# Cutting the attention phase's projection work into smaller tasks and issuing them in more steps of the attention loop

## Chip, cores and metric

The kernel runs on all 8 cores of one Trainium2 chip. Every core computes one batch element; no data passes between the cores. The time is that of the slowest core, in microseconds of device time, as the median of three runs.

## The reference, cut to what matters

The reference is a two-layer backbone. The change lies in the first layer, in its differential softmax attention: 4 heads, each with two query/key maps of width 64 and one value of width 128, over 2304 tokens (256 of a context prefix and 2048 latent ones). Queries, keys, values and a gate are projections of the normalised input; queries and keys get an RMS norm per 64 columns and a rotary embedding.

```
k_c = attn_heads(pc[1], qk_gain[1])
q_l = attn_heads(pl[0], qk_gain[0], rope) * q_scale
k_l = attn_heads(pl[1], qk_gain[1], rope)
...
s = jnp.einsum('bqhmd,bkhmd->bhmqk', q, k, preferred_element_type=jnp.float32)
p = jax.nn.softmax(s, axis=-1)
w = p[:, :, 0] - lam * p[:, :, 1]
return jnp.einsum('bhqk,bkhe->bqhe', w.astype(v.dtype), v)
...
y = jnp.concatenate([attn_out(o_al) * jax.nn.silu(pl[3]), hgrn_out(o_bl) * jax.nn.silu(pl[8])], axis=-1)
```

The other head group of the first layer (a gated linear recurrence) and the second layer (gMLP and short convolution) are not touched.

## The kernel before, in words

A small recorder (`Sched.op`) issues each instruction on its engine in the order in which the Python code calls it. It puts a semaphore wait ahead of an instruction for each buffer that another engine wrote or still reads. So the order of the calls is the order of each engine's queue, and an instruction that waits holds up all that stand behind it on its engine. A PSUM bank counts as written by whoever touches it, so two readers of one bank wait for each other.

The first layer runs in stages: modulation vectors, normalisation with transposes, the projection of attention head 0 by itself, the attention of heads 0 to 3, then the recurrence heads and the output projection.

**Attention of a head.** It has 4 blocks of 512 queries. A block has 36 steps, `u` = 0 to 35: 18 key tiles of 128, each for the two maps. A step (`emit_exp_pv`, L630 to L637) is an exponential on ScalarE (ACT) over a 128x512 score tile in PSUM (L634), then four matmuls on TensorE (PE) that multiply it by the values (L636, "PV" below), then the score matmul of step u+3 (L627). The scores use three PSUM banks and the exponentials four buffers, so ACT can be up to three steps ahead. At a block's end the scores of the next block's steps 0 to 2 are issued, VectorE (DVE) reads the sums out (`epilogue1`, L647 to L651), and only then PE may zero the three sum banks (L676) and go on. The row statistics of the output (`epilogue1b`, L660 to L664) are issued in step 3 of the next block: four rounds between DVE and ACT, in which two tiny ACT instructions (L661, L662) wait for a DVE one each time. The transposes of the output (`epilogue2`, L671, L672) follow in step 11.

**Projection tasks.** While head h attends, the projections of head h+1 are made by tasks, small closures that stand in one list (`proj_tasks`); the loop takes the next task from the list at every odd `u` (L692), behind that step's PV and score matmul. For queries and keys there is an item per 512 tokens (4 for queries, 4 for keys, and one of 256 context keys without rotation), and an item has five tasks:
- m1: 8 projection matmuls into a PSUM bank (L456).
- m2: ACT copies the bank to SBUF (L461), GpSimd (POOL) squares it (L462), DVE multiplies by the gain (L463).
- m3: two f32 matmuls, one that sums the squares (L469) and one that swaps the rotation partners (L473), into two banks.
- m4: ACT takes the logarithm of the sum (L477) and the exponential of it (L478), POOL and DVE make the two halves of the rotation (L482, L483).
- m5: POOL adds them (L487), DVE scales and writes the result (L493).

The values follow in 5 groups of four 128-token tiles, two tasks each: 32 matmuls (L521) and an ACT copy (L528). The gate follows in 4 groups of three tasks: 32 matmuls (L541); an ACT exponential and a DVE step (L546, L547); two ACT instructions and a DVE one (L552 to L554). That is 45 + 10 + 12 = 67 tasks for 72 odd steps of a head. Head 3 has no tasks. Head 0's own tasks run ahead of the attention, one behind the other with nothing between them, through five PSUM banks; during the attention the tasks share two banks (6 and 7).

## Time and profile before

| | us |
|---|---|
| median of 3 runs | 2436.36 (2433.37 to 2468.74) |
| the profiled execution's own time | 2434.83 |
| its span, slowest core (core 3) | 2433.2 |
| spans of the 8 cores | 2417.8 to 2433.2 |

The span runs from the first to the last instruction of the slowest core, and the profiled execution's time is 1.6 us more than it. Over the span PE is busy for 58%, ACT for 38%, DVE for 36% and POOL for 16%. A busy share says little about a stage, since the stages have different limits. PE's granted clock is a share of 2.4 GHz and is either 1.0 or 0.5 at a time; the mean over the span is 0.74.

### The profile page before, as it was taken

Reading aid. Unit: us, or ns where it says so; the run is one execution under the profiler, and the core shown is the slowest. Engines: PE = TensorE matmul, PEld = TensorE weight load, DVE = VectorE, ACT = ScalarE, POOL = GpSimd, SP = SyncE. Lnnn points to the kernel's source line nnn. Section 1 sums busy time; section 2 is a strip of 40 time slices with the busy share of each in tenths; the row PEclk is TensorE's granted clock in tenths of the full one; section 3 lists DMA queues with packets and bytes.
Section 4 is the critical chain, followed back from the end, with each engine's and each line's share of the span. In section 5 each row is a group of like instructions: output and inputs, shape, how many; then the busy total and the mean of one; then the engine's idle time right before and its main releaser. Section 6 shows DMA issues by size and latency. Waiting matters only on the chain.

```text
span 2433.2 us, 29731 instructions; the slowest of 8 cores (2417.8 to 2433.2 us)
## 1 busy us (share of the span) xinstructions
PE 1416.1 (58%) x9012; PEld 787.4 (32%) x9012; DVE 869.1 (36%) x2234; ACT 919.6 (38%) x1868; POOL 401.2 (16%) x419
## 2 busy tenths in 40 slices
PE   3513577767767767665246424542653376598769
PEld 0112244444444444432133213222322333343324
DVE  1114332222222221224353444334345545462343
ACT  1124336556656556536213502550253105332100
POOL 2110232212203210001210130013012101121220
PEclk7555689988988988777557755855676576699879
DMA  6642010010010020000200020001000055301213
GB/s 209 208 109 86 18 18 1 1 18 1 1 18 1 6 23 1 1 1 0 22 1 1 1 22 1 1 7 16 1 0 1 1 173 96 35 1 10 26 70 139
DMA packets 87236, 81.85 MB, mean 34 GB/s; under 512 B 64612, under 2 KB 68900, under 8 KB 86820
## 3 DMA queue, kind: packets, MB, share of 16 engines
q0 software_dynamic: 60512, 29.36, 8.3%
q1 hardware_dynamic: 26568, 50.59, 6.4%
q8 instruction: 76, 1.25, 0.2%
q14 instruction: 80, 0.66, 0.1%
HBM read 88.33 MB, written 8.39 MB: 40 GB/s over the span
## 4 chain that ended last, share of the span: by engine, by line
PE 36%; DVE 17%; DMA 15%; ACT 15%; issue 12%; POOL 4%; DVEq 1%; ACTq 1%; SPq 0%; POOLq 0%
PE psum L636 6%; PE psum L1014 5%; PE psum L627 4%; DMA arena<-ada_w 4%; DMA arena<-odd_w_in 4%; DVE arena L909 3%; PE psum L788 3%; DMA arena<-x 3%; PE psum L456 2%; ACT arena L634 2%; DMA arena<-even_w_in 2%; PE psum L1096 2%; POOL arena L862 2%; DVE arena L846 2%; PE psum L1161 2%
## 5 line engine op out<-in xcount | busy, mean ns | idle before, releaser
L634 ACT ACTIVATE arena<-psum 128x512 bf16<-128x512 f32 x576 | 300.2, 605 | 123.3 <-PE psum L627 123.1
L636 PE MATMUL psum<-arena 128*128 128x129 bf16 x2304 | 246.3, 234 | 113.5 <-ACT arena L634 110.8
L636 PEld LDWEIGHTS psum<-arena 128*128 128x128 bf16 x2304 | 171.3, 105 | 243.9 <-issue 228.8
L627 PE MATMUL psum<-arena 128*128 128x512 bf16 x576 | 237.9, 422 | 0.5 <-DVE arena L554 0.5
L872 PE MATMUL psum<-arena 128*64 128x128 bf16 x288 | 35.3, 294 | 223.3 <-DVE arena L864 174.1
L348 PE MATMUL psum<-arena 128*128 128x128 f32 x272 | 65.4, 421 | 142.3 <-DVE arena L346 133.9
L862 POOL TENSOR_TENSOR arena<-arena 128x512 f32<-128x512 f32 (+1 forms) x40 | 46.2, 1155 | 603.3 <-ACT arena L860 596.5
L1014 PE MATMUL psum<-arena 128*128 128x512 bf16 x512 | 120.0, 394 | 39.4 <-DVE arena L1004 39.4
L952 ACT COPY arena<-psum 64x512 f32<-64x512 f32 x32 | 18.5, 579 | 293.9 <-PE psum L950 293.9
L909 DVE SCALAR_TENSOR_TENSOR arena<-arena,psum 128x128 f32<-128x128 f32 x280 | 91.4, 346 | 90.2 <-POOL arena L890 63.2
L898 PE MATMUL psum<-arena 64*128 64x128 bf16 x288 | 40.1, 300 | 118.5 <-DVE arena L909 118.5
L872 PEld LDWEIGHTS psum<-arena 128*64 128x64 bf16 x288 | 27.2, 156 | 243.4 <-issue 243.4
L348 PEld LDWEIGHTS psum<-arena 128*128 128x128 f32 x272 | 53.3, 222 | 155.6 <-issue 155.6
L837 PE MATMUL psum<-arena 128*128 128x512 bf16 (+1 forms) x320 | 92.5, 452 | 0.0
L664 POOL TENSOR_TENSOR arena<-arena 128x128 bf16<-128x128 f32 x64 | 27.5, 429 | 367.0 <-DVE arena L663 365.1
L1096 PE MATMUL psum<-arena 128*128 128x512 bf16 x384 | 87.2, 385 | 0.0
L1014 PEld LDWEIGHTS psum<-arena 128*128 128x128 bf16 x512 | 51.0, 100 | 108.0 <-issue 52.0
L341 ACT ACTIVATE arena<-arena 128x1024 bf16<-128x1024 f32 x34 | 35.7, 1050 | 124.7 <-DVE arena L1017 75.1
L462 POOL TENSOR_TENSOR arena<-arena 128x512 f32<-128x512 f32 (+1 forms) x36 | 42.9, 1191 | 230.1 <-ACT arena L461 159.2
L296 PE MATMUL psum<-arena 128*2 128x512 bf16 x96 | 42.4, 597 | 65.7 <-DVE arena L290 41.1
L788 PE MATMUL psum<-arena 128*128 128x512 bf16 (+1 forms) x320 | 78.1, 395 | 1.3 <-ACT arena L672 1.3
L942 PE MATMUL psum<-arena 64*64 64x128 bf16 x256 | 32.9, 306 | 78.4 <-DVE arena L959 54.1
(186 smaller groups left out, 2767.3 us busy)
## 6 DMA issues: line engine op xcount, KB each, us to landing
arena<-x SPq DMA_DIRECT2D x32, 512.0 KB, 3.7
arena<-ada_w POOLq DMA_DIRECT2D x12, 1024.0 KB, 6.5
arena<-ada_w SPq DMA_DIRECT2D x12, 1024.0 KB, 12.7
arena<-even_w_in POOLq DMA_DIRECT2D x36, 256.0 KB, 4.4
out<-arena SPq DMA_DIRECT2D x16, 512.0 KB, 2.6
arena<-even_w_out SPq DMA_DIRECT2D x8, 512.0 KB, 5.7
arena<-odd_w_in POOLq DMA_DIRECT2D x16, 256.0 KB, 4.4
arena<-odd_w_out SPq DMA_DIRECT2D x8, 512.0 KB, 6.1
```

Of the source, the lines that this page charges most:

```text
L348: S.op("pe", lambda k=k: pe.transpose(out=pt[:, k, :], in_=xn[s][:, k * 128:(k + 1) * 128], identity=identF), reads=[d_xn[s], d_const], wr ...
L456: S.op("pe", lambda k=k: pe.matmul(bank(bp)[:, 0:ntok], lhsT=wA[slot][:, which, k, :], rhs=hT[:, k, tok0:tok0 + ntok], start=(k == 0), sto ...
L627: S.op("pe", lambda: pe.matmul(bank(sb), lhsT=kTm[:, j * 128:(j + 1) * 128], rhs=qT[hp][:, i * 512:(i + 1) * 512], start=True, stop=True), ...
L634: S.op("act", lambda: act.activation(out=Et[es], in_=bank(sb), func=AF.Exp), reads=[PB[sb]], writes=[d_E[es]])
L636: S.op("pe", lambda t=t: pe.matmul(acc(m, t)[:, 0:129], lhsT=Et[es][:, t * 128:(t + 1) * 128], rhs=vaug[hp][:, j, 0:129], start=False, sto ...
L788: S.op("pe", lambda k=k: pe.matmul(bank(bv)[:, 0:nt], lhsT=wB[:, grp, k, :], rhs=hT[:, k, t0:t0 + nt], start=(k == 0), stop=(k == 7)), rea ...
L837: S.op("pe", lambda k=k: pe.matmul(bank(bf)[:, 0:nt], lhsT=wB[:, 2 + d, k, :], rhs=hT[:, k, t0:t0 + nt], start=(k == 0), stop=(k == 7)), r ...
L862: S.op("pool", lambda: pool.tensor_tensor(out=T_g[:, 0:nt], in0=T_kk[:, 0:nt], in1=T_g[:, 0:nt], op=ALU.mult), reads=[D_["kk"]], writes=[D ...
L872: S.op("pe", lambda cc=cc: pe.transpose(out=pk[0:64, cc, :], in_=T_kg2[:, cc * 64:(cc + 1) * 64], identity=identB), reads=[D_["kk"], d_con ...
L909: S.op("dve", lambda c=c, sp_=sp_, sn_=sn_, jj=jj: dve.scalar_tensor_tensor(out=Sring[d][:, sn_, :], in0=Sring[d][:, sp_, :], scalar=eL[d] ...
L1014: S.op("pe", lambda k=k, n=n, i=i: pe.matmul(bank(bp), lhsT=yT[:, k, i * 128:(i + 1) * 128], rhs=wo[:, k, n * 512:(n + 1) * 512], start=(k ...
L1096: S.op("pe", lambda k=k, g=g, bb=bb: pe.matmul(bank(bb), lhsT=hT[:, k, i * 128:(i + 1) * 128], rhs=wC[:, g, k, :], start=(k == 0), stop=(k ...
```

## The change

A query or key item now covers 256 tokens: 8 items for queries, one of context and 8 for keys, 17 in place of 9, with five tasks each as before. The two f32 matmuls of m3 write the two halves of one PSUM bank. The 32 matmuls of a value or gate group are two tasks of 16. The loop takes a task at every step whose `u` is not a multiple of 6, five steps in six instead of every second one. There are 85 + 14 + 16 = 115 tasks for 120 such steps of a head. Head 0's own projection goes through the same, finer tasks.

```
--- before.py
+++ after.py
@@ -468,19 +468,18 @@
             st["bs"] = bs
             S.op("pe", lambda: pe.matmul(bank(bs)[:, 0:ntok], lhsT=bonesS, rhs=t_sq[s][:, 0:ntok], start=True, stop=True), reads=[d_tsq[s], d_Ar], writes=[PB[bs]])
             if rope:
-                br = nextbank()
-                st["br"] = br
-                S.op("pe", lambda: pe.matmul(bank(br)[:, 0:ntok], lhsT=permS, rhs=t_qg[s][:, 0:ntok], start=True, stop=True), reads=[d_tqg[s], d_Ar], writes=[PB[br]])
+                assert ntok <= 256
+                S.op("pe", lambda: pe.matmul(bank(bs)[:, 256:256 + ntok], lhsT=permS, rhs=t_qg[s][:, 0:ntok], start=True, stop=True, skip_group_check=True), reads=[d_tqg[s], d_Ar], writes=[PB[bs]])
 
         def m4():
             bs = st["bs"]
             S.op("act", lambda: act.activation(out=t_rs[s][:, 0:ntok], in_=bank(bs)[:, 0:ntok], func=AF.Ln, scale=1.0 / 64, bias=epsT[:, 0:1]), reads=[PB[bs], d_A], writes=[d_trs[s]])
             S.op("act", lambda: act.activation(out=t_rs[s][:, 0:ntok], in_=t_rs[s][:, 0:ntok], func=AF.Exp, scale=-0.5), reads=[d_trs[s]], writes=[d_trs[s]])
             if rope:
-                br = st["br"]
+                br = bs
                 p0 = tok0 - CTX
                 S.op("pool", lambda: pool.tensor_tensor(out=t_a[s][:, 0:ntok], in0=t_qg[s][:, 0:ntok], in1=cosT[:, p0:p0 + ntok], op=ALU.mult), reads=[d_tqg[s], d_Ar], writes=[d_ta[s]])
-                S.op("dve", lambda: dve.tensor_tensor(out=t_b[s][:, 0:ntok], in0=bank(br)[:, 0:ntok], in1=sinT[:, p0:p0 + ntok], op=ALU.mult), reads=[PB[br], d_Ar, d_tsq[s], d_tqg[s]], writes=[d_tb[s]])
+                S.op("dve", lambda: dve.tensor_tensor(out=t_b[s][:, 0:ntok], in0=bank(br)[:, 256:256 + ntok], in1=sinT[:, p0:p0 + ntok], op=ALU.mult), reads=[PB[br], d_Ar, d_tsq[s], d_tqg[s]], writes=[d_tb[s]])
 
         def m5():
             if rope:
@@ -498,12 +497,12 @@
         hp = h % 2
         slot = h % 2
         items = []
-        for i in range(4):
-            items.append(qk_item(h, 0, CTX + i * 512, 512, True, lambda i=i: [(qT[hp][:, i * 512:(i + 1) * 512], 0, 128)], d_qT[hp][i]))
+        for i in range(8):
+            items.append(qk_item(h, 0, CTX + i * 256, 256, True, lambda i=i: [(qT[hp][:, i * 256:(i + 1) * 256], 0, 128)], d_qT[hp][i // 2]))
         items.append(qk_item(h, 1, 0, 256, False, lambda: [(kT0[hp][0:64, 0:256], 0, 64), (kT1[hp][64:128, 0:256], 64, 128)], d_kT[hp][0]))
-        for i in range(4):
-            t0 = CTX + i * 512
-            items.append(qk_item(h, 1, t0, 512, True, lambda t0=t0: [(kT0[hp][0:64, t0:t0 + 512], 0, 64), (kT1[hp][64:128, t0:t0 + 512], 64, 128)], d_kT[hp][1 + i]))
+        for i in range(8):
+            t0 = CTX + i * 256
+            items.append(qk_item(h, 1, t0, 256, True, lambda t0=t0: [(kT0[hp][0:64, t0:t0 + 256], 0, 64), (kT1[hp][64:128, t0:t0 + 256], 64, 128)], d_kT[hp][1 + i // 2]))
         tasks = []
         for it in items:
             tasks.extend(it)
@@ -511,35 +510,43 @@
         def v_task(grp):
             st = {}
 
-            def a():
-                tiles = list(range(grp * 4, min(grp * 4 + 4, 18)))
-                bp = nextbank()
-                st["bp"] = bp
-                pv = bank(bp).rearrange("p (j c) -> p j c", c=128)
-                for jj, ti in enumerate(tiles):
-                    for k in range(8):
-                        S.op("pe", lambda k=k, jj=jj, ti=ti: pe.matmul(pv[:, jj, :], lhsT=hT[:, k, ti * 128:(ti + 1) * 128], rhs=wA[slot][:, 2, k, :], start=(k == 0), stop=(k == 7)),
-                             reads=[d_wA[slot], d_hT[ti]], writes=[PB[bp]], inc=(k == 7 and jj == len(tiles) - 1))
+            tiles = list(range(grp * 4, min(grp * 4 + 4, 18)))
+
+            def half(lo, hi):
+                def f():
+                    if lo == 0:
+                        st["bp"] = nextbank()
+                    bp = st["bp"]
+                    pv = bank(bp).rearrange("p (j c) -> p j c", c=128)
+                    for jj in range(lo, min(hi, len(tiles))):
+                        ti = tiles[jj]
+                        for k in range(8):
+                            S.op("pe", lambda k=k, jj=jj, ti=ti: pe.matmul(pv[:, jj, :], lhsT=hT[:, k, ti * 128:(ti + 1) * 128], rhs=wA[slot][:, 2, k, :], start=(k == 0), stop=(k == 7)),
+                                 reads=[d_wA[slot], d_hT[ti]], writes=[PB[bp]], inc=(k == 7))
+                return f
 
             def b():
                 bp = st["bp"]
                 pv = bank(bp).rearrange("p (j c) -> p j c", c=128)
                 n = len(list(range(grp * 4, min(grp * 4 + 4, 18))))
                 S.op("act", lambda: act.copy(out=vaug[hp][:, grp * 4:grp * 4 + n, 0:128], in_=pv[:, 0:n, :]), reads=[PB[bp]], writes=[d_v[hp][grp]])
-            return [a, b]
+            return ([half(0, 2), half(2, 4), b] if len(tiles) > 2 else [half(0, 2), b])
 
         def g_task(grp):
             st = {}
 
-            def a():
-                bp = nextbank()
-                st["bp"] = bp
-                pv = bank(bp).rearrange("p (j c) -> p j c", c=128)
-                for jj in range(4):
-                    ti = 2 + grp * 4 + jj
-                    for k in range(8):
-                        S.op("pe", lambda k=k, jj=jj, ti=ti: pe.matmul(pv[:, jj, :], lhsT=hT[:, k, ti * 128:(ti + 1) * 128], rhs=wA[slot][:, 3, k, :], start=(k == 0), stop=(k == 7)),
-                             reads=[d_wA[slot], d_hT[ti]], writes=[PB[bp]], inc=(k == 7 and jj == 3))
+            def half(lo, hi):
+                def f():
+                    if lo == 0:
+                        st["bp"] = nextbank()
+                    bp = st["bp"]
+                    pv = bank(bp).rearrange("p (j c) -> p j c", c=128)
+                    for jj in range(lo, hi):
+                        ti = 2 + grp * 4 + jj
+                        for k in range(8):
+                            S.op("pe", lambda k=k, jj=jj, ti=ti: pe.matmul(pv[:, jj, :], lhsT=hT[:, k, ti * 128:(ti + 1) * 128], rhs=wA[slot][:, 3, k, :], start=(k == 0), stop=(k == 7)),
+                                 reads=[d_wA[slot], d_hT[ti]], writes=[PB[bp]], inc=(k == 7))
+                return f
 
             def b():
                 bp = st["bp"]
@@ -552,7 +559,7 @@
                 S.op("act", lambda: act.activation(out=t_gs, in_=t_gs, func=AF.Ln), reads=[], writes=[d_tgs])
                 S.op("act", lambda: act.activation(out=t_gs, in_=t_gs, func=AF.Exp, scale=-1.0), reads=[], writes=[d_tgs])
                 S.op("dve", lambda: dve.tensor_tensor(out=gateA[hp][:, grp * 4:grp * 4 + 4, :], in0=pv, in1=t_gs.rearrange("p (j c) -> p j c", c=128), op=ALU.mult), reads=[PB[bp], d_tgs], writes=[d_gA[hp][grp]])
-            return [a, b, c]
+            return [half(0, 2), half(2, 4), b, c]
 
         for grp in range(5):
             tasks.extend(v_task(grp))
@@ -689,7 +696,7 @@
                     if dq[0] <= 0:
                         deferred.remove(dq)
                         dq[1]()
-                if tasks and u % 2 == 1:
+                if tasks and u % 6 != 0:
                     tasks.pop(0)()
             uc[0] += 36
             if i + 1 < 4:
```

In the following rows L456, L461 and L469 have the same line numbers in both kernels. Behind them the numbers of the changed kernel differ: its exponentials of the scores are L641 (before: L634), PV L643 (L636), the score matmul L634 (L627), the second f32 matmul of m3 L472 (L473), the logarithm and exponential of m4 L476 and L477 (L477 and L478), the statistics of the epilogue L668 and L669 (L661 and L662).

On ACT, in the first block of head 0, one whole query item of before reads so, from the exponentials ahead of its copy to those behind its m4:

```order
L634 ACTIVATE arena<-psum 128x512 x6
L461 COPY arena<-psum 128x512
L634 ACTIVATE arena<-psum 128x512 x4
L477 ACTIVATE arena<-psum,arena 128x512
L478 ACTIVATE arena<-arena 128x512
```

In the changed kernel the same place reads:

```order
L641 ACTIVATE arena<-psum 128x512 x4
L461 COPY arena<-psum 128x256
L641 ACTIVATE arena<-psum 128x512 x2
L476 ACTIVATE arena<-psum,arena 128x256
L477 ACTIVATE arena<-arena 128x256
```

Between the copy and the logarithm stand two exponentials where four stood, and a whole item has six where it had ten.

On PE, the stretch from an item's m1 to its m3 in the first block of head 0 was:

```order
L456 MATMUL psum<-arena 128x512 x8
L636 MATMUL psum<-arena 128x129 x4
L627 MATMUL psum<-arena 128x512
L636 MATMUL psum<-arena 128x129 x4
L627 MATMUL psum<-arena 128x512
L636 MATMUL psum<-arena 128x129 x4
L627 MATMUL psum<-arena 128x512
L636 MATMUL psum<-arena 128x129 x4
L627 MATMUL psum<-arena 128x512
L469 MATMUL psum<-arena 128x512
L473 MATMUL psum<-arena 128x512
```

It now is:

```order
L456 MATMUL psum<-arena 128x256 x8
L643 MATMUL psum<-arena 128x129 x4
L634 MATMUL psum<-arena 128x512
L643 MATMUL psum<-arena 128x129 x4
L634 MATMUL psum<-arena 128x512
L469 MATMUL psum<-arena 128x256
L472 MATMUL psum<-arena 128x256
```

Two PV and score pairs lie between m1 and m3 where four lay, and m1 and m3 are half as long.

At the start of a block, ACT in the changed kernel has (the first rows are the last step of the block before and steps 0 to 2 of the new one, L668 and L669 are the epilogue's statistics):

```order
L641 ACTIVATE arena<-psum 128x512 x4
L461 COPY arena<-psum 128x256
L641 ACTIVATE arena<-psum 128x512
L668 ACTIVATE arena<-arena 128x1
L669 ACTIVATE arena<-arena 128x1
```

Three more pairs of L668 and L669 follow, then the exponential of step 4, and then the logarithm of the item whose copy stands above. In the first three blocks of heads 0 to 2 the copy of an item whose m1 stands in step 1 now lies ahead of the exponential of step 3 and so of the statistics. Before, the m1 of a copy at that place stood in the block before, at step 35 or earlier.

## Rows read from the trace of the kernel before

**Rows 1.** Timeline: first zeroing of head 0 and of head 3 (start us, us, engine, line).
```profile
349.13 0.81 PE L676 MATMUL psum<-arena 128*128 128x512 bf16 x3
...
907.43 0.58 PE L676 MATMUL psum<-arena 128*128 128x512 bf16 x1 [5.04 <-DVE arena L647]
```

**Rows 2.** Busy time by stage: head 0's projection (steady part), head 0's attention.
```profile
core 3: us, PE busy (x) PEld busy (x) DVE busy (x) ACT busy (x) POOL busy (x), PEclk, DMA share, GB/s
...
309.20:329.60 20.40, 11.50 (x36) 4.20 (x36) 8.82 (x12) 5.95 (x10) 12.11 (x10) 1.00 0.00 0
...
349.10:532.50 183.40, 136.24 (x1126) 83.25 (x1123) 48.41 (x144) 108.55 (x223) 38.86 (x42) 0.90 0.08 8
```

**Rows 3.** Groups of instructions: the PV matmuls (busy, mean ns, idle before, releaser).
```profile
L636 PE MATMUL psum<-arena 128*128 128x129 bf16 x2304 | 246.3, 234 | 113.5 <-ACT arena L634 110.8
```

**Rows 4.** Timeline of one query item in head 0's second block, from m1 to m1.
```profile
418.86 1.89 PE L456 MATMUL psum<-arena 128*128 128x512 bf16 x8
...
420.58 0.39 PE L636 MATMUL psum<-arena 128*128 128x129 bf16 x4
...
420.84 0.59 ACT L461 COPY arena<-psum 128x512 f32<-128x512 f32 x1 [1.59 <-PE psum L456]
421.03 0.39 PE L636 MATMUL psum<-arena 128*128 128x129 bf16 x4
...
421.32 2.07 ACT L634 ACTIVATE arena<-psum 128x512 bf16<-128x512 f32 x4
...
422.07 0.39 PE L636 MATMUL psum<-arena 128*128 128x129 bf16 x4 [0.43 <-ACT arena L634]
...
426.29 0.39 PE L636 MATMUL psum<-arena 128*128 128x129 bf16 x4 [0.39 <-ACT arena L634]
...
428.20 1.89 PE L456 MATMUL psum<-arena 128*128 128x512 bf16 x8
```

**Rows 5.** Timeline of the 256-token context item, in the same block.
```profile
411.04 0.37 ACT L461 COPY arena<-psum 128x256 f32<-128x256 f32 x1 [1.99 <-PE psum L456]
...
411.31 2.14 ACT L634 ACTIVATE arena<-psum 128x512 bf16<-128x512 f32 x4
...
411.62 0.72 POOL L462 TENSOR_TENSOR arena<-arena 128x256 f32<-128x256 f32 x1 [2.26 <-ACT arena L461]
...
413.06 0.60 PE L469 MATMUL psum<-arena 128*128 128x256 f32 x2
...
415.34 0.48 ACT L477 ACTIVATE arena<-psum,arena 128x256 f32<-128x256 f32 x1
415.91 0.42 ACT L478 ACTIVATE arena<-arena 128x256 f32<-128x256 f32 x1
416.23 3.02 ACT L634 ACTIVATE arena<-psum 128x512 bf16<-128x512 f32 x6
```

**Rows 6.** Timeline where head 0's third block begins.
```profile
437.43 1.89 PE L456 MATMUL psum<-arena 128*128 128x512 bf16 x8
...
443.63 0.58 PE L676 MATMUL psum<-arena 128*128 128x512 bf16 x1 [3.67 <-DVE arena L647]
...
445.96 0.64 PE L636 MATMUL psum<-arena 128*128 128x129 bf16 x4
...
446.82 0.64 PE L636 MATMUL psum<-arena 128*128 128x129 bf16 x4
447.12 0.60 ACT L634 ACTIVATE arena<-psum 128x512 bf16<-128x512 f32 x1 [5.43 <-PE psum L627]
...
452.15 1.07 ACT L634 ACTIVATE arena<-psum 128x512 bf16<-128x512 f32 x2
```

**Rows 7.** Timeline of head 0's own projection: m1 of three items and the next.
```profile
270.73 3.57 PE L456 MATMUL psum<-arena 128*128 128x512 bf16 x8 [5.13 <-DVE arena L358]
...
301.88 1.04 PE L456 MATMUL psum<-arena 128*128 128x256 bf16 x8
...
305.47 3.29 PE L456 MATMUL psum<-arena 128*128 128x512 bf16 x8
...
333.33 8.53 PE L521 MATMUL psum<-arena 128*128 128x128 bf16 x144
```

## The prediction

> **What bounds the kernel now.** I read the busy time by stage first, then the groups with what ended their idle time, then the timeline of one projection item, and last the timeline of a block's start. The change touches only the 62.6 us in which head 0 is projected alone (from its first m1 to the first value matmul [rows 7]) and the three heads' attention with tasks. The first zeroing of head 0 and that of head 3 [rows 1] lie 558.3 us apart; that is 12 blocks of 46.5 us. In one such head PE is busy for 136 of 183 us and ACT for 109, at a mean granted clock of 0.90 [rows 2]: neither is full. What the reader is to see is how they wait for each other. PV sat idle for 110.8 us in all behind an exponential of ACT [rows 3].
>
> Where that comes from stands in one query item, which takes ten steps and 9.34 us (418.86 to 428.20 [rows 4]). The m1 matmuls hold PE for 1.72 us, until 420.58. Their results are complete 0.17 us later (418.86 + 1.89), and ACT's copy starts 0.26 us after the slot's end. ACT has stood since its last exponential, because the copy is next in its queue. The exponential behind the copy starts 0.48 us after it (421.32) and PV follows 0.75 us later (422.07). PE meanwhile had two PV and score pairs of 0.45 us each (420.58 to 421.03 is one) and then waits 0.43 us. A second wait of 0.39 us ends at 426.29, behind m4's two ACT instructions. So a task costs PE more than its matmuls: a round trip PE, ACT, PE, of which only the pairs that stand between hide something.
>
> **The change, part by part.** The arithmetic stays; its places move. Now one pair hides a round trip in place of two, and there are twice as many round trips.
>
> I walk one new item from the end of m1's slot (time 0), at full clock, with the durations of the 256-token item [rows 5]. The copy starts at 0.26. The next exponential starts 0.27 later (411.04 to 411.31), at 0.53, and its PV at 1.28. PE had one pair, to 0.45, and waits 0.83. That pair ends at 1.73. POOL's square starts 0.58 behind the copy's start and takes 0.72, so it ends at 1.56 and m3 need not wait. The two f32 matmuls of m3 take 0.43 each (0.60 less the 0.17 of completion), to 2.59. The logarithm reads the bank that the second one now also writes, so it waits for both and starts at 2.85. The second exponential of m4 starts 0.57 later and the next score exponential 0.32 after that (415.34, 415.91, 416.23), at 3.74; its PV starts at 4.49. PE had one pair after m3, to 3.04, and waits 1.45. The two PVs behind follow at ACT's pace of 0.48 to 0.49 ((3.02 - 0.60) / 5 in the last of rows 5), at 4.98 and 5.47; the pair ends at 5.92 and m1, with half the columns, takes 0.86. The period is 6.78 us for six steps, 1.13 us a step, where 0.934 was measured.
>
> The same walk with the old order gives about the 9.34 that the trace shows, since its two waits are rows; it is the new order that no row shows. Its bounds: PE's work alone is 6 x 0.45 + 0.86 + 0.86 = 4.42 us (all waits hidden), and at half clock the same walk gives 10.1 us (pairs 0.86, m1 and m3 1.72 each). I take 6.78, as each piece of it has a row.
>
> **The start of a block.** The old one [rows 6]: PV of step 35 ends at 437.43, DVE's epilogue lets PE zero at 443.63, PV of step 0 starts at 445.96 at half clock (a pair takes 0.86). The exponential of step 3 starts at 447.12, the four rounds of statistics follow, the exponential of step 4 starts at 452.15 and its PV 0.75 later: 6.94 us from PV 0 to PV 4. In the new order the copy of step 2 stands ahead of the exponential of step 3, and it waits for an m1 that itself stands behind PV 0 and PV 1: 2 x 0.86 + 1.72 + 0.26 = 3.70, exponential 3 at 3.97, exponential 4 after 5.03 more at 9.00, PV 4 at 9.75. Queued behind that copy are the exponential of step 3, all the statistics and, through them, PV 4 on PE. That is a new hold of 2.8 us, against which m1 and m3 lie hidden, as one m1 and one m3 did before.
>
> **A block.** Before: 6.2 from PV 35 to zeroing, 2.33 to PV 0, 6.94 to PV 4, then 32 steps at 0.934 = 29.9; the sum is 45.4 (measured mean 46.5). After: 6.2 + 2.33 + 9.75, then 3.7 to the end of the next m1 (1.38 for the rest of m4 on ACT, 0.49 x 2, 0.45, 0.86), four periods = 27.1, and 4.9 to the end of PV 35; the sum is 54.0. The difference is 8.6 us, for blocks 0 to 2 of a head, 26 us. Block 3 receives 25 tasks where it had 13, mainly two more value groups: each has 1.72 us of matmuls and a wait of 1.0 us behind its copy (1.49 less one pair), some 5 us. So 31 us a head and 93 us for three, less 3 us since head 0's first block has no block before it: **90 us**.
>
> **Head 0 alone.** Here nothing lies between tasks. The context item, without rotation, takes 3.59 us from m1 to m1 (301.88 to 305.47 [rows 7]); with the second f32 matmul a new item takes 4.02. 16 x 4.02 + 3.59 = 67.9 against 62.6: **5 us** more. Bounds: 0, if the short items run as densely as the long ones, and +35, if all their PE work (1.72) runs at half clock.
>
> **What costs nothing.** One bank in place of two makes DVE's product with the sine wait for the logarithm too (0.48 us). DVE is busy for 48 of 183 us in a head and the result is not read before the next head; in the serial stretch it is inside the 4.02 only in part, which the upper bound covers. The additional instructions of POOL and DVE lie on engines with room. Their cover would go if POOL's square came late: m3 then waits for POOL, and each 0.1 us costs 5 us over 51 items. The weight transfers keep their places.
>
> Sum: 2434.8 + 90 + 5 = 2530. The profiled execution lies 1.5 us under the median, which changes nothing: **2530 us**, 3.8% slower.
>
> **Rivals.** *The denser tasks fill PE (faster).* PE's work per period is 4.42 us and ACT's 4.1 (6 x 0.49 + 0.27 + 0.57 + 0.32), so both have room in 6.78. If ACT ran far enough ahead that neither copy nor logarithm let PE wait, and the hold at the block's start fell away, a block would be 6.2 + 2.33 + 6.94 + 32 x 0.737 = 39.0, that is 6.4 less, over nine blocks 57; with +5 for head 0 the time is 2383, 2.1% faster. It decides from a period of 5.6 us down, where the block is the old one. For it speaks that the old gaps of PE total more than 40 us a head; against it that the old order, with two pairs between, already shows both waits [rows 4].
>
> *Block starts take in more.* PE and ACT stand for some 15 us there anyway. If the hold costs nothing and one item's excess over the plain steps more (6.78 - 6 x 0.49 = 3.8) vanishes in each block, 8.6 shrinks to 2.0: 9 x 2.0 + 15 + 5 is 38, and the time 2473, within 2%. Against it: the order puts only one item's m1 and m3 there.
>
> *The clock falls in the gaps.* The new period has PE busy for 65%, in short bursts. A third of the 51 periods at half clock would cost 17 x 3.3 = 56 us more: 2586. Against it: the serial projection, with PE busy for 11.5 of 20.4 us, was granted 1.00 [rows 2]. For it: around a block's start, where PE stands for some 5 us, PE ran at half clock [rows 6]. The Trainium skill (TensorE: Matmul & The Clock Gate, section "A second HAM failure mode: psum-queue depth-cycling") says that frequent short idles between groups of matmuls can make the clock swing between its two levels; by that rule the time would be this rival's 2586. The stretch of 20.4 us just named does not agree with it, at gaps of the size that I expect.
>
> **How the numbers follow.** The forecast has a chance of 0.62, the falling clock 0.15 (both slower), the fuller block starts 0.15 (within 2%), the filled PE 0.08 (faster). 2% is 49 us, about what a measurement of this kernel can tell from no change. So slower 0.77, same 0.15, faster 0.08. The range runs from 2450, which leaves out the filled PE and part of the block-start rival, to 2590, which takes in the falling clock and head 0's upper bound only in part. The forecast's own range is 2500 to 2560 (a period of 6.3 to 7.3 us).
>
> **What would show it.** Right: m1 to m1 in head 1's attention is close to 6.8 us; PV's idle time behind the exponential rises from 110.8 us to some 200; blocks 0 to 2 take about 55 us and block 3 about 52; PV 0 to PV 4 at a block's start takes 9 to 10 us; the stages from the recurrence on are unchanged. Wrong: a period under 5.6 us, an m3 that waits for POOL, half clock in the middle of blocks, or head 0's projection moved by more than 20 us.

## The result: slower by 5.5%, and the profile after

The changed kernel takes 2570.46 us (median of 8 runs, 2566.7 to 2603.61) where the kernel before, run beside it, takes 2437.32 us (median of 10). The ratio is 1.0552, with a 95% interval of 1.0539 to 1.0565. The forecast was 2530 us and slower; 2570 lies in its range of 2450 to 2590, but not in the forecast's own narrower one of 2500 to 2560, and the loss is 133 us where 95 were worked out. By the number alone the third rival's 2586 is nearer; the rows below have to tell which mechanism it was. (In some executions the cores of one die run at a lower clock and end some tens of us later; ratios leave these out, so that those of `e1_order` and `e12_final` rest on two executions each, and where the profiled execution was of this kind, in `e9_start` and `e12_final`, figures by stage and step are those of the other die's cores 4 to 7.)

Line numbers are each kernel's own; in the kernel after the exponential is L641, PV is L643, the score L634, m1 L456, the copy L461, m3 L469 and L472, the logarithm and its exponential L476 and L477, and the zeroing L683.

The stage table is worked out from the traces: the starts of m1 and of the zeroing matmuls on each core, and the median over the 8 cores.

| us | before | after | forecast of the difference | difference |
|---|---|---|---|---|
| start to first m1 | 268.4 | 263.4 | 0 | -5.0 |
| head 0's own projection, first m1 to first zeroing | 76.7 | 96.8 | +5 | +20.1 |
| attention of heads 0 to 2 | 555.1 | 683.9 | +90 | +128.8 |
| of it: a block 0, 1 or 2 (mean) | 47.0 | 57.9 | +8.6 | +10.9 |
| of it: a block 3 (mean) | 44.1 | 54.4 | +5 | +10.3 |
| from head 3 on | 1522.1 | 1520.1 | 0 | -2.0 |

So the places are the forecast ones, the head's two kinds of block and the serial stage, and each of the three costs more than was priced. The span medians differ by 141.8 us, the slowest cores (2433.2 and 2568.8) by 135.6.

First the groups of instructions, the row that answers to [rows 3] (busy us, mean ns, then idle time and what ended it):

```profile
L643 PE MATMUL psum<-arena 128*128 128x129 bf16 x2304 | 251.3, 238 | 198.9 <-ACT arena L641 197.7
```

PV's idle time behind ACT's exponential went from 110.8 to 197.7 us; some 200 were forecast. A growth of 87 us, beside a loss of 133, stands in this one row.

Then the timeline of one query item in a block's middle, m1 to m1, which answers to [rows 4, 5]:

```profile
454.17 1.03 PE L456 MATMUL psum<-arena 128*128 128x256 bf16 x8
455.04 0.39 PE L643 MATMUL psum<-arena 128*128 128x129 bf16 x4
...
455.29 0.37 ACT L461 COPY arena<-psum 128x256 f32<-128x256 f32 x1 [1.23 <-PE psum L456]
455.56 1.09 ACT L641 ACTIVATE arena<-psum 128x512 bf16<-128x512 f32 x2
...
456.31 0.39 PE L643 MATMUL psum<-arena 128*128 128x129 bf16 x4 [0.67 <-ACT arena L641]
...
456.75 0.59 PE L469 MATMUL psum<-arena 128*128 128x256 f32 x2
...
457.62 0.39 PE L643 MATMUL psum<-arena 128*128 128x129 bf16 x4
...
457.87 0.47 ACT L476 ACTIVATE arena<-psum,arena 128x256 f32<-128x256 f32 x1 [1.22 <-PE psum L472]
...
459.48 0.39 PE L643 MATMUL psum<-arena 128*128 128x129 bf16 x4 [1.26 <-ACT arena L641]
...
460.90 1.04 PE L456 MATMUL psum<-arena 128*128 128x256 bf16 x8
```

The period is 460.90 - 454.17 = 6.73 us (forecast 6.78). PE stands twice, for 0.67 and 1.26 us (forecast 0.83 and 1.45). Each time a pair of PV and score lies between the task's matmuls and the ACT instruction that reads them, ACT stands for 1.2 us until those matmuls end, and the exponential that PE needs next is queued behind that instruction.

The start of a block answers to [rows 6]; first the kernel after, up to the transposes in step 11 of the new block (L678), then rows of before that were not shown yet: the first square and the first statistic of its block start, and PV 4 with the PV behind it.

```profile
420.77 0.59 PE L683 MATMUL psum<-arena 128*128 128x512 bf16 x1 [5.03 <-DVE arena L654]
...
423.10 0.64 PE L643 MATMUL psum<-arena 128*128 128x129 bf16 x4
...
426.82 0.37 ACT L461 COPY arena<-psum 128x256 f32<-128x256 f32 x1 [9.84 <-PE psum L456]
...
427.09 0.60 ACT L641 ACTIVATE arena<-psum 128x512 bf16<-128x512 f32 x1
427.30 0.36 DVE L463 TENSOR_SCALAR arena<-arena 128x256 f32<-128x256 f32 x1 [5.15 <-ACT arena L461]
427.40 0.73 POOL L462 TENSOR_TENSOR arena<-arena 128x256 f32<-128x256 f32 x1 [12.43 <-ACT arena L461]
427.57 0.71 DVE L667 SCALAR_TENSOR_TENSOR arena<-arena 128x128 f32<-128x128 f32 x1
...
428.38 0.29 ACT L668 ACTIVATE arena<-arena 128x1 f32<-128x1 f32 x1 [0.68 <-DVE arena L667]
...
432.92 0.58 ACT L641 ACTIVATE arena<-psum 128x512 bf16<-128x512 f32 x1
...
433.64 0.59 PE L643 MATMUL psum<-arena 128*128 128x129 bf16 x4 [4.27 <-ACT arena L641]
...
435.81 0.64 PE L643 MATMUL psum<-arena 128*128 128x129 bf16 x4
...
436.67 0.64 PE L643 MATMUL psum<-arena 128*128 128x129 bf16 x4
...
443.78 0.38 PE L678 MATMUL psum<-arena 128*128 128x128 bf16 x4
...
445.49 0.59 PE L643 MATMUL psum<-arena 128*128 128x129 bf16 x4 [1.32 <-ACT arena L641]
```

```profile
445.32 0.28 DVE L660 SCALAR_TENSOR_TENSOR arena<-arena 128x128 f32<-128x128 f32 x1
...
447.62 0.28 ACT L661 ACTIVATE arena<-arena 128x1 f32<-128x1 f32 x1
...
452.87 0.39 PE L636 MATMUL psum<-arena 128*128 128x129 bf16 x4 [1.71 <-ACT arena L634]
...
453.36 0.39 PE L636 MATMUL psum<-arena 128*128 128x129 bf16 x4
```

PV 0 to PV 4 takes 433.64 - 423.10 = 10.54 us where 9.75 was forecast and 6.94 stood before. The copy starts 3.72 after PV 0 and the exponential of step 3 is 0.27 behind it, as walked. The 0.8 us that the walk lacks lie on DVE. The item's gain multiplication (L463, 427.30), which waits for the late copy, now stands ahead of the epilogue's first square (L667), so the first statistic starts 1.29 us after the exponential of step 3 (427.09 to 428.38), where it was 0.50 before (447.12 to 447.62) and the square was done by then (445.32). Some 0.4 us of it is this place in the queue. The other 0.4 is the square itself: it takes 0.71 us, with POOL's square (L462) running beside it. So it is in all 64 such block starts on the 8 cores (0.70 to 0.71 us); at the other 64 starts, without the item, it takes 0.28. And behind PV 4 pairs take 0.86 us again (435.81 to 436.67): PE has just stood for 4.27 us, and a second spell at half clock follows, into the m1 at 437.53. In the kernel before, PE stood there for 1.71 us and a pair took 0.49 at once (452.87 to 453.36). Last, PE stands for 1.32 us ahead of PV 12, since ACT copies the transposes of step 11 out (444.26 to 444.84) ahead of the next exponential; the kernel before has this wait too, with an item's copy in it (1.81 us, up to 461.86).

Last the busy time by stage, for head 0's items alone and for head 0's attention (answering to [rows 2]), of after and, for the first, of before (columns as in [rows 2]):

```profile
265.20:347.00 81.80, 50.84 (x209) 32.29 (x210) 27.19 (x56) 21.73 (x51) 31.98 (x48) 0.73 0.00 1
363.50:590.40 226.90, 141.48 (x1221) 97.19 (x1218) 61.85 (x184) 114.70 (x247) 41.96 (x66) 0.88 0.06 7
```

```profile
270.70:333.30 62.60, 42.02 (x106) 15.50 (x107) 21.32 (x28) 17.52 (x28) 28.18 (x24) 0.80 0.00 1
```

In the attention PE's busy time went from 136.24 to 141.48 us and ACT's from 108.55 to 114.70, while the stage took 43.5 us more: the time is waits. In the serial stage the granted clock fell from 0.80 to 0.73.

### The profile page after: what moved, and what is told of

Read it like the earlier page. It is cut to its first block, busy times and chain, and to the rows that moved or that the text cites. A ratio compares the mean times of both kernels' runs of the same rounds, so it can differ in the third digit from the quotient of the medians.

```text
span 2568.8 us, 31245 instructions; the slowest of 8 cores (2558.9 to 2568.8 us)
## 1 busy us (share of the span) xinstructions
PE 1448.7 (56%) x9396; PEld 850.1 (33%) x9396; DVE 904.2 (35%) x2346; ACT 941.3 (37%) x1964; POOL 415.3 (16%) x515
## 3 DMA queue, kind: packets, MB, share of 16 engines
q8 instruction: 79, 1.29, 0.2%
## 4 chain that ended last, share of the span: by engine, by line
PE 36%; DVE 17%; ACT 16%; DMA 14%; issue 12%; POOL 4%; DVEq 1%; ACTq 1%; POOLq 0%; SPq 0%
PE psum L643 6%; PE psum L1021 4%; PE psum L634 4%; DMA arena<-ada_w 4%; DMA arena<-odd_w_in 3%; ACT arena L641 3%; DVE arena L916 3%; PE psum L795 3%; PE psum L456 3%; DMA arena<-x 2%; PE psum L1103 2%; DMA arena<-even_w_in 2%; POOL arena L869 2%; DVE arena L853 2%; PE psum L1168 2%
## 5 line engine op out<-in xcount | busy, mean ns | idle before, releaser
L643 PE MATMUL psum<-arena 128*128 128x129 bf16 x2304 | 251.3, 238 | 198.9 <-ACT arena L641 197.7
L641 ACT ACTIVATE arena<-psum 128x512 bf16<-128x512 f32 x576 | 305.2, 601 | 86.0 <-PE psum L634 85.9
L643 PEld LDWEIGHTS psum<-arena 128*128 128x128 bf16 x2304 | 174.0, 106 | 320.2 <-issue 309.6
L634 PE MATMUL psum<-arena 128*128 128x512 bf16 x576 | 242.8, 430 | 7.3 <-DVE arena L561 7.3
L1021 PE MATMUL psum<-arena 128*128 128x512 bf16 x512 | 121.0, 396 | 39.9 <-DVE arena L1011 39.9
L869 POOL TENSOR_TENSOR arena<-arena 128x512 f32<-128x512 f32 (+1 forms) x40 | 46.2, 1155 | 599.4 <-ACT arena L867 590.0
L462 POOL TENSOR_TENSOR arena<-arena 128x256 f32<-128x256 f32 x68 | 44.2, 649 | 410.8 <-ACT arena L461 380.4
L463 DVE TENSOR_SCALAR arena<-arena 128x256 f32<-128x256 f32 x68 | 40.2, 591 | 163.3 <-ACT arena L461 163.1
L844 PE MATMUL psum<-arena 128*128 128x512 bf16 (+1 forms) x320 | 94.4, 458 | 0.0
L456 PE MATMUL psum<-arena 128*128 128x256 bf16 x544 | 91.0, 323 | 5.1 <-DVE arena L358 5.1
L1103 PE MATMUL psum<-arena 128*128 128x512 bf16 x384 | 87.5, 386 | 0.0
L461 ACT COPY arena<-psum 128x256 f32<-128x256 f32 x68 | 25.2, 371 | 143.1 <-PE psum L456 143.1
```

The lines of the kernel that those rows point to most:

```text
L456: S.op("pe", lambda k=k: pe.matmul(bank(bp)[:, 0:ntok], lhsT=wA[slot][:, which, k, :], rhs=hT[:, k, tok0:tok0 + ntok], start=(k == 0), sto ...
L634: S.op("pe", lambda: pe.matmul(bank(sb), lhsT=kTm[:, j * 128:(j + 1) * 128], rhs=qT[hp][:, i * 512:(i + 1) * 512], start=True, stop=True), ...
L641: S.op("act", lambda: act.activation(out=Et[es], in_=bank(sb), func=AF.Exp), reads=[PB[sb]], writes=[d_E[es]])
L643: S.op("pe", lambda t=t: pe.matmul(acc(m, t)[:, 0:129], lhsT=Et[es][:, t * 128:(t + 1) * 128], rhs=vaug[hp][:, j, 0:129], start=False, sto ...
L844: S.op("pe", lambda k=k: pe.matmul(bank(bf)[:, 0:nt], lhsT=wB[:, 2 + d, k, :], rhs=hT[:, k, t0:t0 + nt], start=(k == 0), stop=(k == 7)), r ...
L869: S.op("pool", lambda: pool.tensor_tensor(out=T_g[:, 0:nt], in0=T_kk[:, 0:nt], in1=T_g[:, 0:nt], op=ALU.mult), reads=[D_["kk"]], writes=[D ...
```

## The experiments

Theory: each dependent pair of tasks that stands one step apart costs PE a round trip through ACT, and the change has twice as many of them with half the cover. The main rivals: it is the number of instructions or tasks; or the clock; or the shared bank.

The numbers by step below are worked out from the traces: the time from a block's first PV group, medians over blocks 1 and 2 of heads 0 to 2 on all cores; the third column is a third of the time from PV 12 to PV 30.

| kernel | PV 0 to 4 | PV 4 to 12 | six steps, in PV 12 to 30 | PV 0 to next PV 0 |
|---|---|---|---|---|
| before | 6.91 | 9.06 | 6.00 | 46.44 |
| after | 10.54 | 11.68 | 6.78 | 57.26 |
| `e1_order` | 7.23 | 9.58 | 4.75 | 43.22 |
| `e6_phase3` | 9.58 | 11.55 | 6.29 | 54.15 |
| `e9_start` | 6.91 | 12.16 | 7.03 | 54.65 |
| `e10_fill` | 8.83 | 10.42 | 6.78 | 54.15 |

**The order alone** (`e1_order`). The tasks of neighbouring items are interleaved, so that another item's task and a second pair lie between any two tasks that depend on each other; the instructions stay. The order needs two things more: two slots of a head stay empty, and m1, m3 and the epilogue's transposes have fixed side banks in place of the next one in turn. (In turn, too, m1 and m3 of an item get different banks; no run has the fixed banks alone.)

```
-        for it in items:
-            tasks.extend(it)
+        for n_, it in enumerate(items):
+            for j_, off in enumerate((0, 2, 4, 6, 8)):
+                seq[5 * n_ + off] = it[j_]
...
```

> The changed kernel with the same 17 items per head, the same five tasks each, the same instructions and the same five steps in six, but with the tasks of neighbouring items interleaved in the list: m1 of item k, m4 of item k-1, m2 of k, m5 of k-1, m3 of k. Between m1 and its copy now lie two steps and between m3 and its logarithm two, with the other item's task between, and the copy at a block's start lies behind the statistics. Head 0's own projection and the value and gate tasks keep their order. Theory (round trips that ACT's and PE's queues expose): PE no longer waits within an item, a period of six steps comes down from 6.73 us to 4.4 to 4.7, blocks 0 to 2 from 57.9 us to 40 to 43, the whole to 2410 to 2450 us. Rival (what costs is the cutting itself: twice the instructions, each with its fixed cost): the period and the time stay, 2570 us.

Measured: 2442.71 and 2448.18 us (before 2435.49 beside it). Attention falls from 683.9 to 556.2 us. Blocks 0 to 2 go from 57.9 to 43.6 us, under the 47.0 of the kernel before, and the steady six steps from 6.78 to 4.75. Block 3, whose value and gate tasks were left in their order, stays at 54.6. PV's row:

```profile
L663 PE MATMUL psum<-arena 128*128 128x129 bf16 x2304 | 244.1, 233 | 100.1 <-ACT arena L661 94.6
```

The idle time behind the exponential is halved with the same tasks at the same density. So in these blocks neither the number nor the size of the tasks costs: it is the distance between dependent ones.

**The density alone** (`e3_dense512`). The kernel before, with nothing but the loop's condition changed.

```
-                if tasks and u % 2 == 1:
+                if tasks and u % 6 != 0:
```

> The kernel before with one edit: a task at five steps of six in place of every second step. Items of 512 tokens, three banks, whole value and gate groups; the 67 tasks are done after 67 of 120 slots. Theory (fewer pairs between m1 and its copy and between m3 and its logarithm, and a copy ahead of the statistics at a block's start): an item takes 8.9 us in its six steps, its excess over plain steps rises from 4.4 to 6.0 us, two block starts per head lose 4.7 us: 2490 to 2520 us. Rival (the cutting itself costs): no item is cut, so 2437 us.

Measured: 2521.13 us, ratio 1.0359 (1.0336 to 1.0382). Attention 642.0 us: blocks 0 and 1, which hold nearly all tasks, take some 72 us each, block 2 37 and block 3 33.6. Density alone brings 87 of the 128.8 us, with 512-token items; PV's idle time behind the exponential is 147.4 us:

```profile
L636 PE MATMUL psum<-arena 128*128 128x129 bf16 x2304 | 250.9, 237 | 149.5 <-ACT arena L634 147.4
```

**The free step moved** (`e6_phase3`). `u % 6 != 3` in the place of `u % 6 != 0`, so two pairs lie between m3 and the logarithm in every item.

> The kernel after with the free step at u % 6 = 3 in the place of u % 6 = 0, so that the free step stands between the sum matmuls and the logarithm in every first item of six steps; nothing else. Theory (each dependent pair of tasks one step apart costs the wait for its round trip, 0.67 and 1.26 us in an item): one of the waits shrinks, the period goes from 6.73 to about 6.3 us, blocks 0 to 2 lose about 2 us each, in all 2545 to 2555 us. Rival (it is the number of tasks per step that costs, wherever the free step stands): 2570 us. Rival 2 (the free step did its work at u = 0, where the block's start stood without a task): blocks get longer, over 2580 us.

Measured: 2535.65 us, ratio 1.0411 (1.0392 to 1.043), 35 us under the kernel after, a little more than expected. Its item, m1 to m1, in the timeline:

```profile
451.74 1.04 PE L456 MATMUL psum<-arena 128*128 128x256 bf16 x8
...
453.88 0.39 PE L643 MATMUL psum<-arena 128*128 128x129 bf16 x4 [0.67 <-ACT arena L641]
...
457.12 0.39 PE L643 MATMUL psum<-arena 128*128 128x129 bf16 x4 [0.82 <-ACT arena L641]
...
458.05 1.03 PE L456 MATMUL psum<-arena 128*128 128x256 bf16 x8
```

The first wait is unchanged (0.67); the second, whose round trip got the second pair, fell from 1.26 to 0.82. The period is 6.31 us (6.3 expected). One pair more in the right place is worth 0.44 us an item, the length of that pair. Over a head's items that is some 7 us; the block starts (PV 0 to PV 4 from 10.54 to 9.58) and block 3 (54.4 to 52.0) add most of the rest.

**Head 0's own projection** (`e2_head0`, `e4_twobanks`). In `e2_head0` that stage alone gets 512-token items and two banks for m3, as before:

```
-        for i in range(8):
+        W = 512 if h == 0 else 256
+        for i in range(SEQ // W):
...
```

> The changed kernel with 512-token items and two banks for m3 in head 0's own projection alone, as in the kernel before; heads 1 to 3 as changed. Theory (short items cost more where nothing lies between them, and the granted clock falls in their gaps): the 98 us of that stage go back to 78, the whole to 2550 us. Rival (that stage is longer for a reason other than its items): 2570 us, the stage stays near 98.

Measured: 2560.08 us, ratio 1.0513 (1.0493 to 1.0534). The stage falls from 96.8 to 77.4 us, about the 76.7 of before. But the first m1 starts at 272.5 in place of 263.4 us, ahead of any instruction that was changed, so 10 us come home. In `e4_twobanks` the second f32 matmul of m3 has its own bank again, everywhere:

```
-                S.op("pe", lambda: pe.matmul(bank(bs)[:, 256:256 + ntok], lhsT=permS, ...
+                br = nextbank()
+                S.op("pe", lambda: pe.matmul(bank(br)[:, 0:ntok], lhsT=permS, ...
```

> The changed kernel with a bank of its own for the second f32 matmul of m3, as before the change. Theory: the logarithm waits for the first matmul alone, 0.43 us sooner, and PE's second wait in an item is that much shorter: 48 items, 2545 to 2555 us. Rival (the second wait is set by something else than the shared bank): 2570 us.

Measured: 2549.24 us, ratio 1.0463 (1.0445 to 1.0481). The stage takes 86.8 us, so 10 us less, and attention 668.2, so 16 less. Both timelines of the serial stage, first after, then `e4_twobanks`:

```profile
293.58 0.67 PE L469 MATMUL psum<-arena 128*128 128x256 f32 x2 [1.81 <-POOL arena L462]
...
295.35 0.42 DVE L482 TENSOR_TENSOR arena<-psum,arena 128x256 f32<-128x256 f32 x1 [1.88 <-ACT arena L476]
...
295.92 0.72 POOL L486 TENSOR_TENSOR arena<-arena 128x256 f32<-128x256 f32 x1 [1.66 <-DVE arena L482]
296.60 0.61 POOL L462 TENSOR_TENSOR arena<-arena 128x256 f32<-128x256 f32 x1
...
297.47 0.67 PE L469 MATMUL psum<-arena 128*128 128x256 f32 x2 [1.92 <-POOL arena L462]
...
302.09 1.19 PE L469 MATMUL psum<-arena 128*128 128x256 f32 x2 [1.58 <-POOL arena L462]
```

```profile
290.61 0.67 PE L469 MATMUL psum<-arena 128*128 128x256 f32 x2 [1.42 <-POOL arena L462]
...
292.05 0.42 DVE L483 TENSOR_TENSOR arena<-psum,arena 128x256 f32<-128x256 f32 x1 [1.03 <-PE psum L473]
292.61 0.73 POOL L487 TENSOR_TENSOR arena<-arena 128x256 f32<-128x256 f32 x1 [0.82 <-DVE arena L483]
293.48 0.61 POOL L462 TENSOR_TENSOR arena<-arena 128x256 f32<-128x256 f32 x1
...
294.24 0.67 PE L469 MATMUL psum<-arena 128*128 128x256 f32 x2 [1.43 <-POOL arena L462]
...
266.30:337.50 71.20, 44.74 (x201) 28.21 (x202) 28.25 (x56) 21.75 (x50) 31.67 (x48) 0.81 0.00 1
```

With one bank, DVE's product is released by the logarithm (`<-ACT arena L476`) and not by its matmul (`<-PE psum L473`). POOL's add waits for that product, POOL's square of the next item stands behind the add, and m3 waits for the square. At full clock an item takes 3.89 us (293.58 to 297.47) and with two banks 3.63. The other part is the clock: at 302.09 the matmuls are at half clock, an item then takes 4.6 us (297.47 to 302.09), and the mean over the items is 0.73 where two banks have 0.81 (the stage row above). Only the bank was changed, so the 10 us are the bank's, by both ways together; which share the clock has was not isolated.

**Both repairs, then the values** (`e5_best`, `e7_values`, `e8_serial`). `e5_best` is `e1_order` with `e2_head0`.

> The kernel after with the tasks of neighbouring items interleaved (as in e1_order) and with 512-token items and two banks in head 0's own projection (as in e2_head0). Theory (order costs the attention, the cut items cost head 0's own projection, and the two don't touch each other): the two measured differences add up, 2442.7 - 10.4 = 2432 us, or as little as 2423 us if the whole shortening of the stage (96.8 to 77.4 us) comes home; no faster than the kernel before by over 1%. Rival (what the interleaving gave back hides what the projection stage costs, since both end in the same wait): no change against e1_order, 2443 us.

Measured: 2435.53 us (12 runs), ratio 0.9995 (0.9957 to 1.0032). Stage 77.8, blocks 0 to 2 43.6, block 3 54.5 us: the two effects add. What is left against the kernel before is block 3. `e7_values` interleaves the value and gate tasks too:

```
-            rest, tasks = tasks, []
+            late = (0, 1, 3, 2, 4, 6, 5, 7, 9, 8, 10, 11, 12, 14, 13, 15, 18, 16, 19, 17, ...
+            rest = [(lambda: None) if n_ is None else tasks[n_] for n_ in late]
```

> e5_best with the value and gate tasks of block 3 interleaved in the same way (another matmul task between the last matmuls of a group and its copy or exponential, and between exponential and logarithm of a gate group). Theory (block 3 is long, 54.5 us in after and e1_order, for the same reason as blocks 0 to 2): block 3 goes to about 45 us, three times 9 us, 2395 to 2410 us in all, faster than before. Rival (block 3 is long since its ten halves of value and gate matmuls are PE work that no order hides, or since the head's end stands there): block 3 within 2 us of e5_best, total as e5_best.

Measured: 2406.48 us, ratio 0.9879 (0.9861 to 0.9897). Block 3 falls from 54.5 to 45.8 us. The groups of head 0's block 3, in before, after and `e7_values`:

```profile
L636 PE MATMUL psum<-arena 128*128 128x129 bf16 x144 | 15.7, 237 | 8.6 <-ACT arena L634 8.4
```

```profile
L643 PE MATMUL psum<-arena 128*128 128x129 bf16 x144 | 15.4, 234 | 12.7 <-ACT arena L641 12.5
...
L524 PE MATMUL psum<-arena 128*128 128x128 bf16 x80 | 5.5, 219 | 0.0
```

```profile
L668 PE MATMUL psum<-arena 128*128 128x129 bf16 x144 | 14.9, 229 | 5.8 <-ACT arena L666 5.7
```

After has 80 value matmuls (L524) there that before had done in block 2, 5.5 us of PE, and 4.1 us more of PV's idle time, which the order takes back. `e8_serial` skews head 0's own stage by one item as well (m1 and copy of an item ahead of m3 to m5 of the one before):

```
-            for it in items:
-                tasks.extend(it)
+            for n_ in range(len(items) + 1):
+                if n_ < len(items):
+                    tasks.extend(items[n_][:2])
+                if n_ > 0:
+                    tasks.extend(items[n_ - 1][2:])
```

> e7_values with head 0's own projection skewed by one item: the eight projection matmuls and the copy of item t stand ahead of the three later tasks of item t - 1. Theory (that stage is a chain of round trips between four engines, as the attention's side tasks are): the stage goes from 77 to about 55 to 62 us, total 15 to 20 us under e7_values. Rival (the stage is bound by POOL's three passes or by the clock): stage within 4 us of e7_values, total the same.

Measured: 2390.99 us, ratio 0.9811 (0.9793 to 0.9829). The stage goes from 76.3 to 58.3 us. It too was a chain of round trips.

**The block's start** (`e9_start`, `e10_fill`). `e9_start` keeps tasks out of a block's first four steps:

```
-                if tasks and u % 6 != 0:
+                if tasks and u not in (0, 1, 2, 3, 14, 25):
```

> The kernel after with its six free steps of a block at u = 0, 1, 2, 3, 14, 25 in the place of u % 6 = 0, so that no task stands in the first four steps; still 30 tasks in 36 steps. Theory (the copy of step 2, which waits for an m1 behind PV 0 and PV 1, holds the exponential of step 3 and with it the statistics and PV 4): PV 0 to PV 4 falls from 10.54 to about 6.9 us, but the item that lay in this hold now costs its 3.8 us of excess over plain steps; blocks 0 to 2 go from 58 to about 54 us, total 2535 to 2550 us. Rival (the block's start is long by the wait for DVE's epilogue and the half clock behind it, whatever task stands there): PV 0 to PV 4 stays at 9 us or more, or what it gives comes back in the steps behind, total 2565 to 2580 us.

Measured: 2568.09 us, ratio 1.0539 (1.0522 to 1.0556). PV 0 to PV 4 is 6.91 us, as the theory has it: that copy made the hold. But the rival's number came out. PE now runs all four pairs at half clock and stands for 3.27 us, and the item behind PV 4 is no faster than in the kernel after (PV 4 to PV 12 is 12.16 us, 11.68 there). Blocks 0 to 2 take 55.5 us, 2.4 less, and block 3 58.2, 3.8 more. A hold that covers an item is no pure loss; moving the item out of it pays for the item in the open.

`e10_fill` gives PE unused matmuls while it stands:

```
+                if u == 4 and i > 0:
+                    fill(16)
                 emit_exp_pv(i, u)
...
+                fill(20)
                 zero_acc()
```

> The kernel after with idle work for PE where it stands at a block's start: 20 matmuls of 128x512 between the last score and the zeroing, and 16 ahead of PV 4, into the side bank that is free there; their results are not read. Theory (the half-clock spells at a block's start, the second of which the kernel before does not have, are the part of the loss that the forecast left out): zeroing to PV 0 falls from 2.33 to about 1.4 us, PV 0 to PV 4 from 10.54 to about 8 us, PV 4 to PV 12 from 11.7 to about 9 us, total 2505 to 2530 us. Rival (the spells lie beside waits for ACT and DVE that last anyway): total within 10 us of 2570 us, or above it where the added matmuls stand ahead of needed ones.

Measured: 2542.55 us, ratio 1.0436 (1.0422 to 1.0451), 28 us under the kernel after and above the expected 2505 to 2530. Its block start on PE (L688 are the added matmuls, the last 18 of the 20):

```profile
411.67 4.05 PE L688 MATMUL psum<-arena 128*128 128x512 bf16 x18
416.43 0.38 PE L683 MATMUL psum<-arena 128*128 128x512 bf16 x1 [0.71 <-DVE arena L654]
...
418.38 0.39 PE L643 MATMUL psum<-arena 128*128 128x129 bf16 x4
...
427.21 0.39 PE L643 MATMUL psum<-arena 128*128 128x129 bf16 x4 [0.81 <-ACT arena L641]
```

The block start runs at full clock now. Zeroing to PV 0 falls from 2.33 to 1.95 us (1.4 expected), PV 0 to PV 4 to 8.83 and PV 4 to PV 12 from 11.68 to 10.42; the steady part stays at 6.78. PV 0 to the next PV 0 falls by 3.1 to 54.15 us. That this is close to the forecast's 54.0 is chance: the forecast had priced the first spell, up to PV 3, at half clock, so of the 3.1 us it had missed only the 1.26 behind PV 4. The hold itself stays, since ACT's and DVE's chain sets its end.

**The fills on the best version** (`e11_bestfill`, `e12_final`). `e11_bestfill` is `e8_serial` with the fills of `e10_fill`; in it the fill of a last block overwrites a value group before it is read, so part of the values is not the projection.

> e8_serial with the same added matmuls at each block's start. Theory (PE's clock falls while it waits for DVE's epilogue and costs about 1 us up to PV 0 and 1 to 2 us up to PV 12 in each of the 12 block starts within a head): 2360 to 2375 us. Rival (as above): within 8 us of 2391 us.

Measured: 2394.84 us, ratio 0.981 (0.9779 to 0.984), no change against `e8_serial`. Head 3 falls from 102.4 to 96.7 us and the first m1 starts 6.3 us earlier, but the attention of heads 0 to 2 rises by 10.5: PV 0 to PV 4 in blocks 1 and 2 goes from 7.23 to 11.20. The row of the added matmuls says why:

```profile
379.95 6.32 PE L716 MATMUL psum<-arena 128*128 128x512 bf16 x16 [3.46 <-ACT arena L461]
```

In this order the copy that frees their bank stands behind the statistics on ACT, so they fill no gap: PE stands 3.46 us for the copy, and then they run, for the most part at half clock (6.32 us for 16, where `e10_fill` has 4.05 for 18), ahead of PV 4. `e12_final` leaves them out in heads 0 to 2:

```
+                if u == 4 and i > 0 and h == 3:
+                    fill(16)
...
+                if h == 3 or i < 2:
+                    fill(20)
                 zero_acc()
```

> e8_serial with 20 added matmuls ahead of the zeroing at the starts of blocks 1 and 2 of each head and of head 3's last block too, and 16 ahead of PV 4 in head 3 alone, where no side task shares the bank (e11_bestfill had them at every block's start, where they overwrote a value group that had not been read yet, and waited ahead of PV 4). Theory (the clock at a block's start costs some 2.5 us up to PV 4 in blocks 1 and 2, and about 5.7 us in all of head 3, as e11_bestfill and e10_fill had it there): six such starts give 15 us and head 3 gives 5.7 us, 2365 to 2378 us, faster than before by 2.5 to 3%. Rival (the wait for ACT ends last whatever PE's clock is): 2383 to 2392 us.

Measured: 2371.4 and 2373.3 us, ratio 0.9716 (0.9634 to 0.9799): the lowest times of all, though on two runs, and the interval touches that of `e8_serial` (0.9793 to 0.9829). The number lies where the theory put it, by luck. Head 3 gives 4.7 us (97.7), as expected. Blocks 1 and 2 give nothing in place of 15 (PV 0 to PV 0 is 43.38 against 42.86): zeroing to PV 0 and PV 0 to PV 4 are shorter, by 0.38 and 0.46 us, but PE, now faster up to PV 3, stands for 3.96 in place of 2.31 us ahead of PV 4, and PV 4 to PV 12, again in part at half clock, takes 10.30 in place of 9.57. The fill has moved the loss to another place. The remainder of the gain lies ahead of the first m1 (263.6 against 271.8 us), where nothing was changed, and is not explained.

## Why the prediction was right, and where its size was off

**What bounds it, and the new period: right.** The walk gave 6.78 us for six steps, and the trace has 6.73 in one item and 6.78 as the median. The waits are the two that were named, behind the copy and behind m4. `e1_order` shows the cause by removing it: with the same instructions in another order 128 us of attention go. `e6_phase3` shows the size: one more pair at one of the two places takes 0.44 us off its wait.

**The start of a block: right in kind, 0.8 us short.** The hold was priced at 9.75 and took 10.54 us. The walk followed ACT and PE and took the 5.03 us from the exponential of step 3 to that of step 4 over from before. DVE's gain multiplication, which the item also brings to this place, stands ahead of the epilogue's square, and the square takes 0.71 in place of 0.28 us there, beside POOL's; no run separates the two. "The additional instructions of POOL and DVE lie on engines with room" was true of the busy time, and not of the place in the queue nor of what runs at the same moment.

**A block: +8.6 forecast, +10.9 measured.** The steady part is as forecast: PV 12 to PV 30 takes 20.33 us in blocks 1 and 2, three periods of 6.78. The surplus is ahead of it. PV 4 to PV 12 takes 11.68 us where the walk gives 3.7 + 4.98, about 8.7. Two things are in these 3 us. The first, some 1.7, are the transposes of step 11: the step from PV 11 to PV 12 takes 2.15 us where the walk has 0.49. The forecast left them out of both kernels (the 29.9 us of before, at 0.934 a step, lack them too: PV 4 to PV 12 is 9.06 there and not 7.5), so the difference hardly feels it; it is also one reason why the sum of before, 45.4, came out under the measured 46.4 of these blocks. The second, 1.26, is the clock: the sum put full clock behind PV 4, as the kernel before has it, and forgot that the hold it had just added makes PE stand for 4.27 us. `e10_fill` shows it, by keeping PE busy there. With the 0.8 us of the block's start this makes 2.1 of the 2.3 us that were missing. So the third rival, the falling clock, was right at this one place. In the steady items it was wrong: with PE standing for 0.67 and 1.26 us in each period, m1 takes 1.03 us and pairs 0.44 to 0.49, which is full clock, and so it is in all 120 m1 of steps 19, 25 and 31 of blocks 1 and 2. Behind the transposes, in step 13, 14 of 48 were at half clock, so that the prediction's sign of being wrong, half clock in the middle of blocks, was met in part. The Trainium skill (TensorE: Matmul & The Clock Gate, section "A second HAM failure mode: psum-queue depth-cycling") says that frequent short idles between groups of matmuls can make the clock swing. The steady attention here does not agree with it; the serial stage, with stands of 1.6 to 1.9 us in an item of 4 to 5 us, does swing.

**Block 3: +5 forecast, +10.3 measured.** The forecast charged two value groups. The rows of head 0's block 3 have 2.5 of them (80 matmuls, 5.5 us) and 4.1 us more of waits, and the gate tasks, which the forecast left at their old price, also stand closer to each other; what these cost by themselves was not measured. `e7_values` shows that the order takes 8.7 us of the block away.

**Head 0 alone: +5 forecast, +20 measured.** The 4.02 us for an item are about what it takes at full clock (3.89). The term failed in two ways. "One bank in place of two" was put among the edits that cost nothing, on the ground that DVE's product is not read soon; in the serial stage POOL's add, the next square and so m3 are queued behind it. And the clock of 1.00 was read from a stretch of 20.4 us of the kernel before, whose stage as a whole had 0.80; after has 0.73. The bank is worth 10 of the 20 us (`e4_twobanks`), the smaller items with their cover the rest: with 512 tokens the stage is back at 77.4 (`e2_head0`). By this the stage, at +20.1, passed the line that the prediction's last part had set for being wrong, 20 us.

**The rivals.** The filled PE (2383 us) needed a period under 5.6 us. It is what `e1_order` reaches, with 4.75, but only in another order. That block starts take in more (2473) did not happen: the start took more time, not less; that a hold can cover an item is seen in `e9_start` alone. The falling clock's 2586 lies 16 us from the measured time and the forecast's 2530 40, but a third of the items at half clock is not what the trace has; the nearness is chance.

**The sum.** By the span medians 142 us came where 95 were forecast: 39 us were missing in the attention and 15 in the serial stage, and 7 us came back before the first m1 and from head 3 on, which nobody had forecast. The misses in the changed stages have one sign, since they came in the main from prices taken over from the kernel before where the change had moved something ahead of them.

## What to carry to other kernels

When side work is woven into a loop whose engines wait for each other in order, count for each pair of dependent tasks what stands between them on the producing engine, and compare it with the round trip: here a pair gave 0.44 us of cover and the trips wanted about 1.1 to 1.7. Finer tasks need a wider order: the same tasks, interleaved so that the neighbours in the list do not depend on each other, turned, with head 0's stage repaired and skewed, a loss of 5.5% into a gain of 1.9%. Before a bank or buffer is shared to save space, follow its second reader to the end of its queue.
